# Unit 0's b_x projection and short convolution moved among the head's pairs

## The chip, the cores and the metric

The kernel runs on all 8 cores of one Trainium2 chip. Each core takes one of the 8 prompt sequences (2048 tokens, width 1024) and 16 of the 128 single-token samples, with no communication. The time is device microseconds of the slowest core; lower is better.

## The reference, cut to what matters

One layer of a hybrid decoder. The input is normalised and projected to five streams; one pair of streams goes through a gated 31-tap convolution (group A), one stream through a 4-tap convolution and a gated linear recurrence (group B). Both are mixed back.

```python
u = _rmsnorm(h, g_norm)
z = u @ w_in                       # 1024 -> 5 x 1024
a_val, a_glu, a_gate, b_x, b_gate = split(z)
v = a_val * sigmoid(a_glu)
v, new_a = _causal_dwconv(v, buf_a, w_dw_a, b_dw_a)        # 31 taps
v = silu(_layernorm(v, ln_g, ln_b)) * silu(a_gate)
xb, new_b = _causal_dwconv(b_x, buf_b, w_conv_b, b_conv_b) # 4 taps
yb, h_last = _rglru(xb, h0, w_r, b_r, w_i, b_i, lam)       # gates from xb, then a scan
yb = yb * silu(b_gate)
h = h + concat([v, yb]) @ w_out
h = h + (p @ w_pe) * sigmoid(h @ w_pg)
y = _rmsnorm(h, g_final)
```

## The kernel before, in words

Channels lie on the 128 partitions. The sequence is cut into NT = 4 tiles of 512 tokens and the 1024 channels into 8 chunks c. A projection of one chunk and tile is eight matmuls of 128x128 by 128x512 (line 427, or lines 597 and 599 in a pair). Weights w_in come as 40 pieces into a ring of 8 slots; cast(n) (line 1224) is GpSimd's DMA for the n-th piece in order of first use. The order starts 0, 8, 1, 9, 24, 32, 2, 10, so cast(4) brings w_in[24], the weights of b_x chunk 0, cast(5) those of b_gate chunk 0, cast(6) and cast(7) those of the first units of group A in the loop.

Each engine has its order written out by hand, and the engines meet in semaphores. Two parts matter here.

*The head.* For each tile t the x tile is squared on ScalarE (sq_x), summed over channels (GpSimd and VectorE add_sq, TensorE xstat), turned into a scale on ScalarE (root_x, line 685), and VectorE writes the scaled tile uT in eight steps (uT_scale, line 929; the instructions are line 932). TensorE fills the time with pairs: a_pair(c, nt) (line 589) does value and glu projection of chunk c = 0 or 1 and tile nt, sixteen matmuls, waiting for each of the eight steps of uT when c is 0. ScalarE then takes tanh (tanh_glu, line 714) and VectorE the product (glu, line 971).

*The loop over 32 units* u = 4c + nt of group B. On TensorE a unit has bx(u + 1), conv_b(u), up to two units of group A (a_unit) and of its convolution (conv_a), gates(u), and the projection bg(u). For unit 0 the line that leads to gates(0) is: bx(0) on TensorE; bx_copy(0) on ScalarE (line 711) from PSUM into bxt; taps_b(0) on GpSimd, two of the four taps as two TENSOR_SCALARs and an add (lines 1253, 1257, 1261), while conv_b(0) does the other two as matmuls on TensorE (line 452); xb_bias(0) on VectorE, which adds both (line 951) and copies to bf16 (line 958); gates(0) on TensorE (lines 470 and 472). In units without a_unit, unit 0 above all, TensorE has little to do between conv_b and gates.

In the kernel before, all of unit 0 comes behind the head: TensorE's order ends a_pair(0,3), a_pair(1,3), bx(0), then the loop with bx(1), conv_b(0), gates(0), bg(0), and bx(2), conv_b(1), then the a_units of unit 1. GpSimd's order is add_sq(1), diag_b(0), add_sq(2), cast(4), load_wri(0), add_sq(3), load_taps(0), cast(5), load_taps(1), cast(6), cast(7), load_taps(2), load_taps(3), load_wri(1), diag_b(1), taps_b(0), then the loop, which begins with cast(8) to cast(11). PSUM banks are given out in turn, seven of them, at each projection.

Of the kernel before, what the change touches and what calls it, by code (L numbers as in the profile page):

```python
# [10 lines left out]
ALU = mybir.AluOpType  # L11
# [8 lines left out]
TN = 512  # L20
# [67 lines left out]
def build_nc():  # L88
# [222 lines left out]
    with ExitStack() as es:  # L311
# [68 lines left out]
        def _(pe):  # L380
# [59 lines left out]
            def bx(u):  # L440
                inproj(24 + u // 4, u % 4, ("bx", u), e_bx)

            def conv_b(u):
                c, nt = divmod(u, 4)
                pe.wait_ge(p_dB, c + 1)
                pe.wait_ge(a_bx, u + 1)
                if u == 0:
                    pe.wait_ge(p_zero, 2)
                ps = bank(("cb", u))
                kb = 2 if u < U_4T else KB  # L450
                for k in range(kb):
                    i = pe.matmul(ps[:], lhsT=diagB[c % 2][:, k, :], rhs=bxt[:, nt * TN + k:nt * TN + k + TN], start=(k == 0),  # L452
                                  stop=(k == kb - 1))
                i.then_inc(e_cb, 1)
# [134 lines left out]
            def a_pair(c, nt):  # L589
                nv, ng = POS[c], POS[8 + c]  # L590
                pe.wait_ge(*piece_in(nv))
                pe.wait_ge(*piece_in(ng))
                ps_v, ps_g = bank(("av", c, nt)), bank(("ag", c, nt))
                for kc in range(8):
                    if c == 0:
                        pe.wait_ge(v_uT, 8 * nt + kc + 1)
                    iv = pe.matmul(ps_v[:], lhsT=slot_of(nv)[:, kc * 128:(kc + 1) * 128], rhs=uT[:, kc, nt * TN:(nt + 1) * TN],  # L597
                                   start=(kc == 0), stop=(kc == 7))
                    ig = pe.matmul(ps_g[:], lhsT=slot_of(ng)[:, kc * 128:(kc + 1) * 128], rhs=uT[:, kc, nt * TN:(nt + 1) * TN],  # L599
                                   start=(kc == 0), stop=(kc == 7))  # L600
                iv.then_inc(e_av, 1)
                ig.then_inc(e_ag, 1)
                if nt == NT - 1:
                    sample_in(nv, M_AV + c * NS)
                    sample_in(ng, M_AG + c * NS)
# [6 lines left out]
            a_pair(0, 1)  # L612
            xstat(2)
            a_pair(1, 1)
            a_pair(0, 2)
            xstat(3)
            a_pair(1, 2)
            a_pair(0, 3)
            a_pair(1, 3)
            bx(0)  # L620
            for u in range(NU):
                late = u >= U_ST
                if u == 26:
                    pe.wait_ge(v_smp, V_S["v2"])
                if u < NU - 1 and not late:
                    bx(u + 1)
                conv_b(u)
                if u < NU - 1 and late:
                    bx(u + 1)
                if u == NU - 1:  # L630
                    gate(0)
                    gate(1)
                    held.update(n for n in last if last[n][0] == "gt")
                if u == U_ST:
                    channel_stats()
                for c, nt in A_AT[u]:
                    a_unit(c, nt)
                for i_ in CONV_AT[u]:
                    conv_a(i_)
                gates(u)  # L640
                inproj(32 + u // 4, u % 4, ("bg", u), e_bg)
# [34 lines left out]
        def _(act):  # L676
# [24 lines left out]
            def bx_copy(u):  # L701
                c, nt = divmod(u, 4)
                act.wait_ge(e_bx, u + 1)
                ps = bank_of[("bx", u)]
                if nt == 3:
                    act.activation(out=stB[:, c, :], in_=rq(ps[:])[:, 1:4, 127:128].rearrange("p a b -> p (a b)"),
                                   func=AF.Copy).then_inc(a_stB, 1)
                if u >= 3:
                    act.wait_ge(e_cb, u - 2)
                    act.wait_ge(p_cb, min(u - 2, U_4T))  # L710
                act.activation(out=bxt[:, 3 + nt * TN:3 + (nt + 1) * TN].rearrange("p (q r) -> p q r", r=4),
                               in_=ps[:].rearrange("p (r q) -> p q r", r=4), func=AF.Copy).then_inc(a_bx, 1)

            def tanh_glu(c, nt):
                k = A_NO[(c, nt)]
                act.wait_ge(e_ag, k + 1)
                if k >= 2:
                    act.wait_ge(v_v, k - 1)
                act.activation(out=th[k % 2][:], in_=bank_of[("ag", c, nt)][:], func=AF.Tanh, scale=0.5).then_inc(a_th, 1)  # L719
# [101 lines left out]
            root_x(2)  # L821
            sq_x(3)
            tanh_glu(1, 1)
            tanh_glu(0, 2)
            root_x(3)
            tanh_glu(1, 2)
            tanh_glu(0, 3)
            tanh_glu(1, 3)
            act.wait_ge(v_dec, 3)
            bx_copy(0)  # L830
            for u in range(NU):
                if u < NU - 1:
                    bx_copy(u + 1)
# [94 lines left out]
        def _(dve):  # L928
# [18 lines left out]
            def xb_bias(u):  # L947
                dve.wait_ge(e_cb, u + 1)
                if u < U_4T:
                    dve.wait_ge(p_cb, u + 1)  # L950
                    dve.tensor_tensor(out=xb[u % 4][:], in0=bank_of[("cb", u)][:], in1=xb[u % 4][:], op=ALU.add).then_inc(v_xb, 1)
                else:
                    dve.tensor_scalar(out=xb[u % 4][:], in0=bank_of[("cb", u)][:], scalar1=vcol(V_BCB, u // 4), scalar2=None,
                                      op0=ALU.add).then_inc(v_xb, 1)
                dve.wait_ge(v_xb, u + 1)
                if u >= 2:
                    dve.wait_ge(e_i, u - 1)
                dve.tensor_copy(out=xb16[u % 2][:], in_=xb[u % 4][:]).then_inc(v_xb16, 1)
# [125 lines left out]
            glu(0, 2)  # L1084
            uT_scale(3, range(8))
            glu(1, 2)
            glu(0, 3)
            glu(1, 3)
            for u in range(NU):
                xb_bias(u)  # L1090
                if u == 25:
                    dve.wait_ge(a_smp, A_S["ths"])
                    dve.scalar_tensor_tensor(out=vs[:], in0=ths[:], scalar=1.0, in1=s8(psM[:, M_AV:M_AV + 128]), op0=ALU.add,
                                             op1=ALU.mult).then_inc(v_smp, 1)
                    dve.wait_ge(v_smp, V_S["v2"])
                    dve.tensor_scalar(out=vs[:], in0=vs[:], scalar1=0.5, scalar2=None, op0=ALU.mult).then_inc(v_smp, 1)
                if u >= 2:
                    lru(u - 2)
                if u == U_ST:
                    dve.wait_ge(a_msq, 1)  # L1100
                    dve.tensor_tensor(out=rstd[:], in0=bank_of[("e2",)][:], in1=mean2[:], op=ALU.subtract).then_inc(v_var, 1)
                if u == NU - 1:
                    for n in range(4):
                        center(n)
                for c, nt in A_AT[u]:
                    glu(c, nt)
                for i_ in CONV_AT[u]:
                    gather_stats(i_)
                b_first(u)
                bg_silu(u)  # L1110
                if u == U_ST:
                    dve.wait_ge(v_stA, 8)
                    dve.tensor_scalar(out=stA[:], in0=stA[:], scalar1=0.5, scalar2=None, op0=ALU.mult).then_inc(v_stA2, 1)
# [109 lines left out]
        def _(pool):  # L1223
# [23 lines left out]
            def taps_b(u):  # L1247
                c, nt = divmod(u, 4)
                pool.wait_ge(a_bx, u + 1)
                if u >= 4:  # L1250
                    pool.wait_ge(v_mixB, u - 3)
                    pool.wait_ge(v_hb, u - 2)
                pool.tensor_scalar(out=xb[u % 4][:], in0=bxt[:, nt * TN + 3:nt * TN + 3 + TN], scalar1=wcb_sb[:, c, 3:4],  # L1253
                                   scalar2=vcol(V_BCB, c), op0=ALU.mult, op1=ALU.add).then_inc(p_c3, 1)
                if u > 0:
                    pool.wait_ge(p_cb, u)
                pool.tensor_scalar(out=tap, in0=bxt[:, nt * TN + 2:nt * TN + 2 + TN], scalar1=wcb_sb[:, c, 2:3], scalar2=None,  # L1257
                                   op0=ALU.mult).then_inc(p_c2, 1)
                pool.wait_ge(p_c3, u + 1)
                pool.wait_ge(p_c2, u + 1)  # L1260
                pool.tensor_tensor(out=xb[u % 4][:], in0=xb[u % 4][:], in1=tap, op=ALU.add).then_inc(p_cb, 1)  # L1261

            def add_sq(t):
                q = xsq[t % 2]
# [62 lines left out]
            pool.wait_ge(d_id, 16)  # L1327
            pool.wait_ge(d_cst, 16)
            diag_b(0)
            add_sq(2)  # L1330
            cast(4)
            load_wri(0)
            add_sq(3)
            load_taps(0)
            cast(5)
            load_taps(1)
# [3 lines left out]
            load_taps(3)  # L1340
            load_wri(1)
            diag_b(1)
            taps_b(0)
            for u in range(NV):
                if u > 0:
                    for i_ in (CONV_AT[u - 1] if u < NU else []):
# [222 lines left out]
```

## Time and profile before

| | us |
|---|---|
| median of 3 runs | 656.09 |
| lowest, highest | 655.1, 656.19 |
| the profiled execution | 654.51 |
| its span on the slowest core (core 2) | 653.0 |
| spans of the 8 cores | 647.8 to 653.0 |
| TensorE busy | 603.3 (92% of the span) |
| VectorE, ScalarE, GpSimd busy | 426.7, 368.6, 276.5 |
| mean granted TensorE clock, cores | 0.972 to 0.981 |

The span is the time from the first to the last instruction of a core; the execution's time is 1.5 us more. In a timeline row stand start, duration, engine, line, operation, output and inputs, shapes and how many instructions are merged; in brackets the idle time before it and what ended that. Overlapping matmuls each show 0.38 us, though they follow one another more closely.

### The profile page before, as it was taken

How to read it: one execution, taken by the hardware profiler on the slowest of the kernel's cores; microseconds unless marked ns; L12 is line 12 of the kernel's file. 1: busy time of each engine (PE TensorE's matmuls, PEld its weight loads, DVE VectorE, ACT ScalarE, POOL GpSimd, SP SyncE). 2: the span in 40 equal slices, each digit the busy share in tenths (PEclk: the TensorE clock that was granted, in tenths of full speed). 3: DMA queues.
4: the chain of work that ended last, by engine and by line, in shares of the span. 5: the costliest groups of instructions: out<-in, count | busy, mean ns of one | idle time of the engine just before them, and what ended most of it. 6: DMA issues, size and time to landing. Idle time of an engine off the chain costs nothing.

```text
span 653.0 us, 11098 instructions; the slowest of 8 cores (647.8 to 653.0 us)
## 1 busy us (share of the span) xinstructions
PE 603.3 (92%) x3138; PEld 272.6 (42%) x3138; DVE 426.7 (65%) x642; ACT 368.6 (56%) x586; POOL 276.5 (42%) x297
## 2 busy tenths in 40 slices
PE   3789799999999999999989879999999999999891
PEld 1233344444444444444434334444444444445340
DVE  1567247777778778787798878763284683564574
ACT  3585246686666856667688888761154353342352
POOL 1244636767767767676412489944300000000000
PEclk9989799999999999999999999999999999899896
DMA  8957614524546237361452678879921601850203
GB/s 177 291 149 102 116 22 79 96 45 66 110 64 102 36 58 118 60 104 28 85 92 40 107 145 151 157 166 178 282 70 17 225 2 26 161 182 1 101 34 133
DMA packets 41930, 68.18 MB, mean 104 GB/s; under 512 B 6960, under 2 KB 20656, under 8 KB 40832
## 3 DMA queue, kind: packets, MB, share of 16 engines
q0 software_dynamic: 19616, 28.88, 29.9%
q1 hardware_dynamic: 22256, 38.59, 20.4%
q8 instruction: 28, 0.46, 0.3%
q14 instruction: 30, 0.25, 0.1%
HBM read 79.15 MB, written 10.83 MB: 138 GB/s over the span
## 4 chain that ended last, share of the span: by engine, by line
PE 75%; DVE 8%; issue 5%; ACT 5%; DMA 4%; POOL 1%; DVEq 1%; ACTq 0%; SPq 0%; POOLq 0%
PE psg L427 27%; PE psg L462 8%; PE psg L489 7%; PE psg L514 7%; PE psg L512 6%; PE psg L525 6%; DMA xf<-xT_p 3%; PE psg L597 2%; PE psg L599 2%; PE psg L452 2%; PE psg L529 2%; DVE hb L1053 1%; PE psg L470 1%; DVE xb L1007 1%; PE psg L472 1%
## 5 line engine op out<-in xcount | busy, mean ns | idle before, releaser
L427 PE MATMUL psg<-uT,ring 128*128 128x512 bf16 x896 | 207.5, 382 | 0.0
L427 PEld LDWEIGHTS psg<-uT,ring 128*128 128x128 bf16 x896 | 87.0, 98 | 104.1 <-issue 4.3
L462 PE MATMUL psg<-vI,T 128*128 128x512 bf16 x288 | 66.8, 378 | 0.0
L514 PE MATMUL psg<-mixB,cvb 128*128 128x512 bf16 x256 | 63.8, 394 | 0.0
L1253 POOL TENSOR_SCALAR xb<-bxt,cst_sb 128x512 f32<-128x512 bf16 x24 | 35.4, 1475 | 65.0 <-DVE xb L1007 49.6
L489 PE MATMUL psg<-uT,ring 128*128 128x512 bf16 x256 | 57.7, 387 | 4.3 <-DVE ret L1024 2.8
L1276 POOL TENSOR_TENSOR asq<-aa 128x512 f32<-128x512 f32 x32 | 33.3, 1042 | 65.2 <-ACT aa L740 65.2
L1030 DVE TENSOR_TENSOR hb<-psg,hb 128x512 f32<-128x512 f32 x32 | 22.0, 687 | 47.1 <-PE psg L512 33.6
L775 ACT ACTIVATE mixB<-hb 128x512 bf16<-128x512 f32 x24 | 15.1, 629 | 62.7 <-DVE hb L1030 62.7
L719 ACT ACTIVATE th<-psg 128x512 f32<-128x512 f32 x32 | 19.1, 597 | 48.9 <-PE psg L427 43.0
L462 PEld LDWEIGHTS psg<-vI,T 128*128 128x128 bf16 x288 | 27.5, 97 | 32.9
L1282 POOL TENSOR_TENSOR cv<-cv,accQ 128x512 f32<-128x512 f32 x32 | 39.6, 1266 | 2.9 <-DVE cv L1017 2.8
L489 PEld LDWEIGHTS psg<-uT,ring 128*128 128x128 bf16 x256 | 25.1, 99 | 35.9 <-issue 7.7
L514 PEld LDWEIGHTS psg<-mixB,cvb 128*128 128x128 bf16 x256 | 25.5, 101 | 31.9 <-issue 5.0
L1257 POOL TENSOR_SCALAR cv<-bxt,cst_sb 128x512 f32<-128x512 bf16 x24 | 38.4, 1601 | 0.0
L1013 DVE SCALAR_TENSOR_TENSOR mixB<-xb,thg 128x512 bf16<-128x512 f32 x32 | 35.5, 1110 | 4.2 <-DVE xb L1007 4.2
L726 ACT ACTIVATE cv<-psg,cst_sb 128x512 f32<-128x512 f32 x32 | 21.9, 685 | 23.5 <-PE psg L462 23.0
L982 DVE TENSOR_TENSOR accC<-cv,accC 128x512 f32<-128x512 f32 x31 | 25.8, 831 | 13.6 <-ACT cv L726 13.5
L1007 DVE TENSOR_TENSOR_SCAN xb<-aa,xb,xb 128x512 f32<-128x512 f32 x24 | 30.8, 1284 | 5.8 <-DVE xb L1002 5.8
L1261 POOL TENSOR_TENSOR xb<-xb,cv 128x512 f32<-128x512 f32 x24 | 32.3, 1345 | 3.6
L512 PE MATMUL psg<-cvb,wox 128*128 128x512 bf16 x128 | 32.8, 379 | 0.0
L994 DVE SCALAR_TENSOR_TENSOR thg<-thg,psg 128x512 f32<-128x512 f32 x32 | 22.0, 687 | 15.7 <-ACT thg L746 15.5
(219 smaller groups left out, 1132.6 us busy)
## 6 DMA issues: line engine op xcount, KB each, us to landing
ring<-w_in POOLq DMA_DIRECT2D x40, 256.0 KB, 7.3
T<-taps POOLq DMA_DIRECT2D x32, 288.0 KB, 5.0
xf<-xT_p SPq DMA_DIRECT2D x8, 1024.0 KB, 13.0
hb<-xT_p SPq DMA_DIRECT2D x32, 256.0 KB, 10.9
yT_p<-hb SPq DMA_DIRECT2D x32, 256.0 KB, 2.3
vI<-vch SPq DMA_DIRECT2D x32, 128.0 KB, 2.8
cvb<-cvb SPq DMA_DIRECT2D x28, 128.0 KB, 3.6
cvb<-w_out POOLq DMA_DIRECT2D x12, 256.0 KB, 5.0
```

The lines of the kernel that those rows point to most:

```text
L427: i = pe.matmul(ps[:], lhsT=w[:, kc * 128:(kc + 1) * 128], rhs=uT[:, kc, nt * TN:(nt + 1) * TN], start=(kc == 0), stop=(kc == 7))
L462: i = pe.matmul(ps[:], lhsT=T[i_ % NT_T][:, dq, :], rhs=vI[:, g, dq:dq + TN], start=(dq == 0), stop=(dq == 8))
L489: i = pe.matmul(ps[:], lhsT=slot_of(p)[:, kc * 128:(kc + 1) * 128], rhs=uT[:, kc, nt * TN:(nt + 1) * TN], start=(kc == 0), stop=(kc == 7))
L512: i = pe.matmul(rq(ps[:]), lhsT=wo(kc, m), rhs=vT(kc, s), start=(k == 0), stop=(k == 15))
L514: i = pe.matmul(ps[:], lhsT=wo(kc, m), rhs=mixB[:, kc - 8, s * TN:(s + 1) * TN], start=(k == 0), stop=(k == 15))
L525: i = pe.matmul(ps[:], lhsT=wpg(kc, m), rhs=h16(s, kc), start=(kc == 0), stop=(kc == 7))
L1007: dve.tensor_tensor_scan(out=h[:], data0=aa[u % 2][:], data1=h[:], initial=xb[(u - 1) % 4][:, TN - 1:TN] if nt > 0 else 0.0, op0=ALU.mult, ...
L1013: dve.scalar_tensor_tensor(out=rq(mixB[:, c, nt * TN:(nt + 1) * TN]), in0=nat(h[:]), scalar=0.5, in1=rq(thg[u % 2][:]), op0=ALU.mult, op1= ...
L1253: pool.tensor_scalar(out=xb[u % 4][:], in0=bxt[:, nt * TN + 3:nt * TN + 3 + TN], scalar1=wcb_sb[:, c, 3:4], scalar2=vcol(V_BCB, c), op0=AL ...
L1257: pool.tensor_scalar(out=tap, in0=bxt[:, nt * TN + 2:nt * TN + 2 + TN], scalar1=wcb_sb[:, c, 2:3], scalar2=None, op0=ALU.mult).then_inc(p_ ...
L1276: pool.tensor_tensor(out=a2[u % 2][:], in0=aa[u % 2][:], in1=aa[u % 2][:], op=ALU.mult).then_inc(p_a2, 1)
L1282: pool.tensor_tensor(out=cv[:, n, :], in0=cv[:, n, :], in1=rstd[:], op=ALU.mult).then_inc(p_mul, 1)
```

## The change

bx(0) is put ahead of a_pair(0,2), conv_b(0) ahead of a_pair(0,3), bx_copy(0) behind tanh_glu(1,1), xb_bias(0) behind glu(1,2). On GpSimd taps_b(0) goes behind add_sq(3), ahead of load_taps(0), and cast(4) ahead of add_sq(2). The scratch of taps_b(0) becomes xb[1], since its old one lies in memory that the x tiles hold in the head; so taps_b(1) waits for taps_b(0) before its first write.

```diff
@@ tensor engine @@
             a_pair(1, 1)
+            bx(0)
             a_pair(0, 2)
             xstat(3)
             a_pair(1, 2)
+            conv_b(0)
             a_pair(0, 3)
             a_pair(1, 3)
-            bx(0)
             for u in range(NU):
...
-                conv_b(u)
+                if u > 0:
+                    conv_b(u)
@@ scalar engine @@
             tanh_glu(1, 1)
+            bx_copy(0)
             tanh_glu(0, 2)
...
-            bx_copy(0)
@@ vector engine @@
             glu(1, 2)
+            xb_bias(0)
             glu(0, 3)
             glu(1, 3)
             for u in range(NU):
-                xb_bias(u)
+                if u > 0:
+                    xb_bias(u)
@@ gpsimd, taps_b @@
                 pool.wait_ge(a_bx, u + 1)
+                if u == 1:
+                    pool.wait_ge(p_cb, 1)
...
-                if u > 0:
+                if u > 1:
                     pool.wait_ge(p_cb, u)
-                pool.tensor_scalar(out=tap, ...
+                t_ = xb[1][:] if u == 0 else tap
+                pool.tensor_scalar(out=t_, ...
@@ gpsimd, order @@
             diag_b(0)
+            cast(4)
             add_sq(2)
-            cast(4)
             load_wri(0)
             add_sq(3)
+            taps_b(0)
             load_taps(0)
...
             diag_b(1)
-            taps_b(0)
```

## Rows read from the trace of the kernel before

**Rows 1.** The page, chain that ended last, share of the span by engine
```profile
PE 75%; DVE 8%; issue 5%; ACT 5%; DMA 4%; POOL 1%; DVEq 1%; ACTq 0%; SPq 0%; POOLq 0%
```

**Rows 2.** Timeline of TensorE, core 2, 66 to 89 us: start, duration, instruction
```profile
66.42 3.61 PE L427 MATMUL psg<-uT,ring 128*128 128x512 bf16 x16
69.87 0.60 PE L452 MATMUL psg<-bxt,diagB 128*128 128x512 bf16 x2
74.61 0.58 PE L470 MATMUL psg<-xbh,wri 128*128 128x512 bf16 x1 [4.14 <-DVE xbh L958]
...
75.42 6.20 PE L427 MATMUL psg<-uT,ring 128*128 128x512 bf16 x16
...
81.88 7.07 PE L427 MATMUL psg<-uT,ring 128*128 128x512 bf16 x32
```

**Rows 3.** Timeline of VectorE, core 2, 56 to 75 us
```profile
56.23 5.36 DVE L932 SCALAR_TENSOR_TENSOR uT<-xf,cst_sb,psg 128x512 bf16<-128x512 f32 x8 [2.38 <-ACT psg L692]
...
73.02 0.69 DVE L951 TENSOR_TENSOR xb<-psg,xb 128x512 f32<-128x512 f32 x1 [5.13 <-POOL xb L1261]
```

**Rows 4.** Timeline of GpSimd, core 2, 29 to 73 us
```profile
29.71 0.62 POOL L1244 TENSOR_TENSOR diagB<-identb,cst_sb 128x256 bf16<-128x256 bf16 x1
...
49.84 1.27 POOL L1270 TENSOR_TENSOR xsq<-xsq,xsq 128x512 f32<-128x512 f32 x1
...
51.62 0.54 POOL L1227 DMA_DIRECT2D ring<-w_in  x1
...
71.65 1.26 POOL L1261 TENSOR_TENSOR xb<-xb,cv 128x512 f32<-128x512 f32 x1
```

**Rows 5.** Timeline of ScalarE, core 2, 35 to 69 us
```profile
35.27 4.27 ACT L683 ACTIVATE xsq<-xf 128x512 f32<-128x512 f32 x8
...
52.34 0.60 ACT L719 ACTIVATE th<-psg 128x512 f32<-128x512 f32 x1 [0.27 <-PE psg L599]
...
54.25 0.20 ACT L688 ACTIVATE xsqs<-ones 128x1 f32<-128x1 f32 x1
54.86 0.58 ACT L690 ACTIVATE psg<-psg 128x512 f32<-128x512 f32 x1 [0.41 <-PE psg L413]
...
68.41 0.60 ACT L711 ACTIVATE bxt<-psg 128x512 bf16<-128x512 f32 x1 [1.48 <-PE psg L427]
```

**Rows 6.** Windows, core 2: length, busy by engine, then granted clock, DMA share, GB/s
```profile
79.00:80.00 1.00, 1.00 (x4) 0.29 (x2) 0.17 (x1) 0.60 (x1) 0.80 (x1) 0.50 1.16 209
```

**Rows 7.** Windows, core 2, loop: PE, PEld, DVE, ACT, POOL busy, clock, DMA
```profile
98.00:318.00 220.00, 220.00 (x1176) 101.85 (x1174) 171.24 (x233) 146.51 (x226) 150.20 (x145) 1.00 0.46 75
```

**Rows 8.** Timeline of TensorE, core 4, matmuls behind its first gates
```profile
77.95 4.74 PE L427 MATMUL psg<-uT,ring 128*128 128x512 bf16 x16
```

**Rows 9.** Timeline of TensorE, core 2, pairs (0,2) and (0,3), first and last
```profile
47.16 0.38 PE L597 MATMUL psg<-uT,ring 128*128 128x512 bf16 x1
...
51.81 0.38 PE L599 MATMUL psg<-uT,ring 128*128 128x512 bf16 x1
...
58.05 0.38 PE L597 MATMUL psg<-uT,ring 128*128 128x512 bf16 x1
...
61.95 0.38 PE L599 MATMUL psg<-uT,ring 128*128 128x512 bf16 x1
```

**Rows 10.** DMA issues, 40 to 46 and 50 to 56 us: KB each, us to landing
```profile
ring<-w_in POOLq DMA_DIRECT2D x1, 256.0 KB, 3.7
...
ring<-w_in POOLq DMA_DIRECT2D x3, 256.0 KB, 11.0
```

**Rows 11.** Operations on tile xf, core 2: ns min/median/max, first to last start
```profile
L1441 SPq DMA_DIRECT2D xf<-xT_p x6: 328/544/739, 15.4 to 18.4; - x6
...
DMA to landing us min/median/max: 7.7/13.0/21.3
```

**Rows 12.** Spans and mean granted clocks of two cores
```profile
core 2: 653.0 us, clock 0.972
...
core 4: 651.3 us, clock 0.978
```

## What I expected, before the changed kernel was run

> **What bounds the kernel now.** I read the chain of waits first: 75% of what ended last is TensorE [rows 1]. A change pays only if it takes something out of TensorE's own line. So I read TensorE's instructions in order of time around the head's end, then what the other engines do there.
>
> In that stretch TensorE works through the pairs of the tiles, then bx(0) and bx(1) (16 matmuls from 66.42 us), conv_b(0) (two from 69.87 us), and then stands for 4.14 us before the first gate matmul at 74.61 us, released by VectorE's copy xb16 [rows 2]. The releaser's own line leads back: the copy follows VectorE's bias add at 73.02 us, which had waited 5.13 us for GpSimd [rows 3]; GpSimd's last of three steps runs from 71.65 to 72.91 us, and it could not begin before ScalarE had copied bx(0) at 68.41 us [rows 4, 5]. So after the last pair a serial line ScalarE, GpSimd, VectorE, TensorE is exposed, with only bx(1) and conv_b(0) to cover it.
>
> The stand costs a second time. The 16 matmuls behind it took 6.20 us where 16 took 3.61 us before it [rows 2]; the granted clock of 79 to 80 us is 0.50, the 1.2 GHz level [rows 6]. TensorE had done nothing for four microseconds before the clock fell. The pace at the 2.4 GHz level comes from the 32 matmuls from 81.88 us: (7.07 - 0.38) / 31 = 0.216 us each, so 16 are 3.45 us.
>
> Behind this, from 98 to 318 us, TensorE is busy 220.00 of 220.00 us at clock 1.00, while VectorE has 171 and GpSimd 150 [rows 7]. Nothing there could swallow a shift: what TensorE gains before 98 us moves the whole loop forward. I take the stalls behind 318 us to be local ones between engines, which move with it; that is an assumption of mine, tested by the trace after.
>
> **The change, part by part** (core 2, the slowest, in the profiled execution).
>
> 1. The stand. conv_b(0) gives TensorE free at 69.87 + 2 x 0.216 = 70.30 us; gates start at 74.61 us: 4.31 us. In the new order gates(0) stands behind bx(1) alone, and xb_bias(0) is placed behind glu(1,2). I follow its inputs. bx(0) ends about 48.9 us. ScalarE's copy takes 0.60 us [rows 5] and comes behind tanh_glu(1,1), ending about 52.7 us. taps_b(0) has its three steps in 72.91 - 69.01 = 3.9 us [rows 4, 5], so it ends about 56.6 us. conv_b(0) will be done about 58.8 us. VectorE finishes uT_scale(3) at 56.23 + 5.36 = 61.59 us [rows 3], a little later after the change (part 4), then glu(1,2), bias add 0.69 us and copy: xb16 is there about 63.8 us. TensorE comes to gates(0) about 68.4 us. Over 4 us of margin: the stand goes whole, **-4.31 us**.
>
> 2. The clock. From 74.61 to 81.88 us TensorE did 2 + 16 + 2 = 20 matmuls, 20 x 0.216 = 4.31 us worth, in 7.27 us: 2.96 us lost at the lower level. Without a stand before it, the row just ahead (16 in 3.61 us) is what I expect: **-2.96 us**. This term varies by core: on core 4 the same 16 matmuls took 4.74 us, not 6.20 us [rows 8], so there it is about 1.5 us.
>
> 3. What leaves the line behind the pairs: eight matmuls of bx(0) and two of conv_b(0), 10 x 0.216 = **-2.16 us**.
>
> 4. What comes back earlier. bx(0), 1.73 us, now stands ahead of pair (0,2). That pair ran from 47.16 to 51.81 + 0.22 = 52.03 us, 4.87 us for 3.45 us of matmuls, because it is fed tile by tile by uT_scale(2) [rows 9]. 1.42 us of bx(0) fall into those gaps; **+0.30 us** remains. It passes through xstat(3) to root_x(3), at 54.86 us now, 55.16 us then. ScalarE is no later: its new 0.60 us copy goes where it stood 0.27 us idle and will stand 0.30 us longer, and the small Ln at 54.25 us, moved by about 0.35 us, still ends before 55.16 us [rows 5]. conv_b(0), 0.43 us, stands ahead of pair (0,3), which ran from 58.05 to 62.17 us, 4.12 for 3.45 [rows 9]: start 58.78 us, matmuls done 62.23 us, but uT_scale(3) sets 62.47 us. It costs nothing beyond the 0.30 us. If the cover of both pairs were gone, the price would be all 2.16 us.
>
> 5. GpSimd's queue. cast(4) goes before add_sq(2), into an idle stretch behind diag_b(0) at 29.71 us. taps_b(0) goes behind add_sq(3), which ends at 51.1 us, waits for the copy at 52.7 us and ends about 56.6 us. All that is queued behind it is about 5.5 us later: four tap loads, cast(5), (6), (7), load_wri(1), diag_b(1). cast(5) was sent at 51.62 us [rows 4], now about 57.2 us. The three casts of that batch had a median of 11.0 us to landing [rows 10]: piece 5 lands by about 68.2 us, and bg(0) wants it at 68.9 us. Pieces 6 and 7 (sent at 58.2 and 58.7 us) land about 69 to 71 us and are wanted at 72.8 and 74.5 us. The taps are wanted from 79.7 us. Cost 0; upper bound the batch's slowest kind, 14 us or so for piece 5, a wait of 2 us; below zero is excluded, as nothing of it comes sooner. In the other direction casts 8 to 11 no longer stand behind taps_b(0) and go out from about 63 us.
>
> 6. Piece 4. bx(0) wants it at 47.16 us, not 66.42 us. It is sent at about 30.4 us instead of 40.4 us, where it took 3.7 us in idle DMA engines [rows 10]. Now it shares them with the x tiles, sent from 15.4 to 18.4 us, the slowest with 21.3 us to landing [rows 11]: all x is in by 39.7 us, so piece 4 is in by 39.7 + 3.7 = 43.4 us even if it gets nothing until then. Cost 0, margin 3.8 us.
>
> A rule speaks against this. The Trainium skill, DMA: Bandwidth & Descriptors, Queues, rings and completion order, says each DMA engine takes turns between the queues that have work for it, packet by packet. By it the piece does not wait for x; x waits for the piece. How much that is in this kernel I take from rows below, as a rival.
>
> **The sum:** -4.31 - 2.96 - 2.16 + 0.30 = **-9.1 us** on core 2. Directly: bx(1) starts at 66.72 us, then 8 + 2 + 8 + 8 + 2 = 28 matmuls, 6.05 us, to 72.8 us where 81.88 us stands now. Core 4 loses 1.5 us less to its clock: -7.7 us. Their spans, 653.0 and 651.3 us [rows 12], become 643.9 and 643.6 us. The profiled execution, 654.51 us, would be 645.4 us. The median of the runs shown is 656.09 us, 1.6 us above it, and I don't know which core set it; a gain of 7.7 gives 648.4, of 9.1 gives 647.0. I take **647.6 us**.
>
> **Rivals.**
> - *A late weight piece takes the stand's place.* taps_b(0) holds back the batch of loads; if piece 5 or 7 takes 14 us, bg(0) or the first a_unit waits about 2 us. For it: the median of 11.0 us leaves 0.7 us. Against it: the casts stand early in the batch, and the median is of all three. Time 647.6 + 2.1 = about 649.7 us, more with some clock.
> - *Piece 4 slows the x tiles* (turn-taking between the queues). The piece can hold x back by no more than the 3.7 us it took with the engines to itself [rows 10]. It counts only where ScalarE then waits for x: sq_x(2), eight squares from 35.27 us, began and ran without a wait [rows 5], and sq_x(3) comes only behind it and a tanh, more than 6 us after all x is in. So only a slip of tile 2 could count. Taken at half, 647.6 + 1.8 = 649.4 us.
> - *The gain is smaller still or nil:* the gates' input is late for another reason (a bank, ScalarE's order), or the clock falls anyway somewhere in the head. If the stand stays and only part 3 is won, 656.1 - 1.9 = 654.2 us; with clock and half the stand kept, about 651.
> - *Slower.* The place is bx(0) ahead of pair (0,2). TensorE takes its queue in order, so if piece 4 has not landed at 47.16 us the pairs, uT and everything behind wait. Each microsecond beyond costs one. To end 0.2% slower it has to eat 9.1 + 1.3 us and so land after 57.6 us, 27 us after it was sent, or later than any x transfer here took (21.3 us for 1 MB behind five others). At 28 us: about 657.7 us.
>
> **How the numbers follow.** Chances: forecast 0.78, late piece 0.09, x slowed 0.04, smaller gain 0.05 (a third of it near nothing), slower 0.02, and 0.02 for a gain above 9.1 us. Forecast's own spread 646.0 to 649.0 us: the clock's term between 1.5 and 3.0 us and the 1 us between the runs shown. The range 645.6 to 650.6 us takes in late piece and slowed x, leaving about one in ten out. About 0.2% (1.3 us) is what a measurement of this kernel tells from no change. Faster by more: 0.95; within: 0.03; slower: 0.02.
>
> **What would show it.** In the changed kernel's trace TensorE should have no wait before the first gate matmul, 16 matmuls behind it in 3.6 us, clock 1.00 from 45 us to 98 us, pair (0,2) ending 0.3 us later and then nothing but the order of the diff; the a_unit matmuls at 81.88 us should begin near 72.8 us. GpSimd's first T load should go out near 56.6 us. A wait for DMA on ring at bx(0), bg(0) or the first a_unit would show rivals one, two or four. I am wrong if the gate matmul still waits for xb16, if the clock falls in the head though TensorE is fed, or if less of the shift is left at 318 us than at 98 us.

## The result, and the profile after

| | before | after |
|---|---|---|
| median of 4 runs each, us | 655.66 | 645.85 |
| lowest to highest | 655.10 to 656.19 | 644.64 to 647.32 |
| the profiled execution (span of its slowest core) | 654.51 (653.0) | 646.39 (644.9) |

The ratio is 0.9851, with a 95% interval of 0.9827 to 0.9876: 1.2 to 1.7% faster. Measured again beside the experiments it was 0.9880 (0.9862 to 0.9898). The two intervals overlap between 0.9862 and 0.9876, a gain of some 8 to 9 us. In some executions of either kernel the cores of one die showed a lower granted clock (0.81 on cores 4 to 7 of an execution of the changed kernel that took 747.97 us), and those are left out of the ratios.

The slowest core after is core 4, so it is set against core 4 before. First TensorE's timeline of the changed kernel, core 4: start, duration, instruction, in brackets the idle time before it. Line 410 begins an xstat, 452 is a short convolution, 470 the first gate, 427 a projection.

```profile
42.61 1.02 PE L410 MATMUL psg<-xsq,ones 128*128 128x512 f32 x2
...
48.64 1.89 PE L427 MATMUL psg<-uT,ring 128*128 128x512 bf16 x8
...
53.82 1.02 PE L410 MATMUL psg<-xsq,ones 128*128 128x512 f32 x2
...
59.85 0.59 PE L452 MATMUL psg<-bxt,diagB 128*128 128x512 bf16 x2
...
69.94 0.38 PE L470 MATMUL psg<-xbh,wri 128*128 128x512 bf16 x1
...
70.37 3.62 PE L427 MATMUL psg<-uT,ring 128*128 128x512 bf16 x16
...
74.26 7.07 PE L427 MATMUL psg<-uT,ring 128*128 128x512 bf16 x31
```

The same moments of the kernel before, core 4 (its first row behind the gates stands in [rows 8]):

```profile
43.66 1.02 PE L410 MATMUL psg<-xsq,ones 128*128 128x512 f32 x2
...
54.56 1.02 PE L410 MATMUL psg<-xsq,ones 128*128 128x512 f32 x2
...
82.96 1.24 PE L427 MATMUL psg<-uT,ring 128*128 128x512 bf16 x5
```

The gate matmul at 69.94 us has no bracket: it waited for nothing, where 4.14 us stood in [rows 2]. The 16 matmuls behind it take 3.62 us, where [rows 2] had 6.20 us and [rows 8] 4.74 us. The clock's row says the same for the whole stretch, windows on core 4 (length; PE, PEld, DVE, ACT, POOL busy; granted clock; DMA):

```profile
46.00:98.00 52.00, 51.48 (x266) 23.81 (x270) 30.71 (x47) 31.58 (x52) 30.00 (x33) 1.00 0.53 89
```

**A ruler for the stage.** The cores reach the same instruction up to four microseconds apart: xstat(2) of the kernel before begins at 39.54 us on core 1 and at 43.66 us on core 4. So I measure each core from its own xstat(2), the first row above, to its first a_unit matmul, the last row: on core 4, 82.96 - 43.66 = 39.30 us before, 74.26 - 42.61 = 31.65 us after. Over the eight cores the stage was 39.16 to 40.75 us before (core 2 the longest, mean 39.58) and is 31.64 to 31.65 us after on every one. That is 7.9 us in the mean and 9.1 us on core 2. Ahead of the mark nothing is lost either: xstat(2) begins at 41.1 us in the mean before and at 40.7 us after. From the a_unit matmul to the end of the span the cores need 569.4 us in the mean before and 569.5 us after: as far as these two profiles can tell, nothing is given back. But single cores lie between 567.3 and 571.5 us there, and in the second profiled execution of the changed kernel the mean was 567.9 us, so this holds to a microsecond or two and no closer. The time of a run is that of the unluckiest of eight, so 1 us between two kernels can't be read from the median, while it can from the ruler.

VectorE and GpSimd of the changed kernel, core 4: the bias add and copy for unit 0, then piece 4, the third step of taps_b(0), and the first loads behind it.

```profile
63.90 0.68 DVE L953 TENSOR_TENSOR xb<-psg,xb 128x512 f32<-128x512 f32 x1
64.68 0.43 DVE L960 CAST xbh<-xb 128x512 bf16<-128x512 f32 x1
```
```profile
31.31 0.60 POOL L1231 DMA_DIRECT2D ring<-w_in  x1
...
56.70 1.26 POOL L1268 TENSOR_TENSOR xb<-xb,xb 128x512 f32<-128x512 f32 x1
57.91 0.60 POOL L1242 DMA_DIRECT2D T<-taps  x1
58.51 0.54 POOL L1231 DMA_DIRECT2D ring<-w_in  x1
```

xb16 is ready at 65.1 us and wanted at 69.9 us. The add waits for nothing, where [rows 3] showed 5.13 us for GpSimd.

### The profile page after: what moved, and what is told of

It reads as the page before. It is cut to its first block, busy times and chain, and to the rows that moved or that the text cites. A ratio compares the mean times of both kernels' runs of the same rounds, so it can differ in the third digit from the quotient of the medians.

```text
span 644.9 us, 11041 instructions; the slowest of 8 cores (638.6 to 644.9 us)
## 1 busy us (share of the span) xinstructions
PE 595.0 (92%) x3081; PEld 272.9 (42%) x3138; DVE 427.2 (66%) x642; ACT 368.4 (57%) x586; POOL 276.0 (43%) x297
## 4 chain that ended last, share of the span: by engine, by line
PE 74%; DVE 8%; issue 6%; ACT 5%; DMA 4%; DVEq 1%; POOL 1%; ACTq 0%; SPq 0%; POOLq 0%
PE psg L427 26%; PE psg L462 8%; PE psg L489 7%; PE psg L514 7%; PE psg L512 7%; PE psg L525 6%; DMA xf<-xT_p 3%; PE psg L599 2%; PE psg L452 2%; PE psg L597 2%; PE psg L529 2%; DVE hb L1055 1%; PE psg L470 1%; DVE xb L1009 1%; DMA ring<-w_in 1%
## 5 line engine op out<-in xcount | busy, mean ns | idle before, releaser
L427 PE MATMUL psg<-uT,ring 128*128 128x512 bf16 x875 | 203.0, 379 | 1.2
L514 PE MATMUL psg<-mixB,cvb 128*128 128x512 bf16 x245 | 62.1, 394 | 0.8 <-issue 0.2
L489 PE MATMUL psg<-uT,ring 128*128 128x512 bf16 x249 | 57.0, 386 | 5.0 <-DVE ret L1026 3.2
L1264 POOL TENSOR_SCALAR cv<-bxt,cst_sb 128x512 f32<-128x512 bf16 x23 | 36.2, 1573 | 0.0
L784 ACT ACTIVATE thp<-psg 128x512 f32<-128x512 f32 x32 | 19.1, 597 | 29.1 <-PE psg L525 29.1
```

The lines of the kernel that those rows point to most:

```text
L427: i = pe.matmul(ps[:], lhsT=w[:, kc * 128:(kc + 1) * 128], rhs=uT[:, kc, nt * TN:(nt + 1) * TN], start=(kc == 0), stop=(kc == 7))
L489: i = pe.matmul(ps[:], lhsT=slot_of(p)[:, kc * 128:(kc + 1) * 128], rhs=uT[:, kc, nt * TN:(nt + 1) * TN], start=(kc == 0), stop=(kc == 7))
L514: i = pe.matmul(ps[:], lhsT=wo(kc, m), rhs=mixB[:, kc - 8, s * TN:(s + 1) * TN], start=(k == 0), stop=(k == 15))
L1264: pool.tensor_scalar(out=t_, in0=bxt[:, nt * TN + 2:nt * TN + 2 + TN], scalar1=wcb_sb[:, c, 2:3], scalar2=None, op0=ALU.mult).then_inc(p_c ...
```

## The experiments

Each was timed in the same session as the kernel before. "Stage" is the ruler above. Differences in us from ratios are taken of 655 us.

| run | what is different | ratio to before (95%) | stage, us |
|---|---|---|---|
| before | | 1 | 39.16 to 40.75 |
| x_after | the changed kernel | 0.9880 (0.9862 to 0.9898) | 31.64 |
| x_fill | before, stand filled with matmuls | 0.9958 (0.9944 to 0.9973) | 37.70 to 37.72 |
| x_stand | changed, stand put back | 0.9979 (0.9967 to 0.9991) | 38.27 to 39.52 |
| x_conv | changed, conv_b(0), xb_bias(0) late | 0.9912 (0.9899 to 0.9926) | 34.23; one core 35.92 |
| x_gap | changed, bx(0) ahead of pair (1,2) | 0.9863 (0.9845 to 0.9882) | 32.84 to 33.34 |
| x_cast4 | changed, piece 4 sent as before | 0.9884 (0.9849 to 0.9919) | 31.64 |
| x_taps | changed, taps_b(0) behind the loads | 0.9854 (0.9816 to 0.9892) | 31.64 |
| x_late5 | changed, casts 5 to 7 last in their batch | 0.9953 (0.9937 to 0.9969) | 31.65 to 39.21 |

**The changed kernel again** (x_after).

> The changed kernel again, beside the experiments. My theory: the gain is the stand (4.3 us), the clock behind it (1.5 to 3.0 us by core) and 1.9 us of matmuls that now fill gaps of the pairs, so a ratio near 0.985 to 0.988, and a first gate matmul that waits for nothing.

Measured: 0.988, the first gate matmul without a wait on all eight cores. The ruler gives 31.64 us as in the first session.

**The clock's term alone** (x_fill). Order and stand stay as before; TensorE is only kept at work in it. The matmuls go into the bank that the gates then overwrite.

```diff
             def gates(u):
                 c = u // 4
+                ps = bank(("r", u))
+                if u == 0:
+                    for k in range(18):
+                        pe.matmul(ps[:], lhsT=slot_of(4)[:, k % 8 * 128:(k % 8 + 1) * 128],
+                                  rhs=uT[:, k % 8, 0:TN], start=True, stop=True)
                 pe.wait_ge(v_xb16, u + 1)
                 pe.wait_ge(d_wri[c % 2], 32 * (c // 2 + 1))
-                ps = bank(("r", u))
```

> The kernel before with 18 idle matmuls (3.9 us, written into the bank that the gates overwrite) put into the stand ahead of gates(0): the order of all else stays, only the clock's term is taken out. My theory: the stand remains as time, the 16 matmuls behind it take 3.6 us, and the kernel gains the clock's term alone, 1.5 to 3.0 us, to about 653.5 us. Rival (the clock is no term of its own, the fall would have come anyway): 655.7 us, no change.

Measured: 0.42% (0.27 to 0.56%), 2.8 us faster than before, and 39.58 - 37.71 = 1.9 us in the mean of the stages. TensorE's timeline of x_fill, core 4 (line 470 is the fill here, 473 the first gate):

```profile
68.28 3.83 PE L470 MATMUL psg<-uT,ring 128*128 128x512 bf16 x17
72.27 0.38 PE L473 MATMUL psg<-xbh,wri 128*128 128x512 bf16 x1 [0.16 <-issue]
...
72.70 3.62 PE L427 MATMUL psg<-uT,ring 128*128 128x512 bf16 x16
```

No useful work was moved and no wait shortened, and the 16 matmuls went from 4.74 us [rows 8] to 3.62 us. The clock is a term of its own. The rival of no change falls.

**The stand put back** (x_stand).

```diff
             def gates(u):
                 c = u // 4
                 pe.wait_ge(v_xb16, u + 1)
+                if u == 0:
+                    pe.wait_ge(p_cb, 2)
```

> The changed kernel, but gates(0) also waits for GpSimd's taps_b(1), which ends about 4.9 us behind the moment at which TensorE is ready: the stand is put back, all else stays moved. My theory: the stand's 4.9 us and the clock's 1.5 to 3.0 us come back, 6.4 to 7.9 us, to 652 to 654 us. Rival (slack in the loop absorbs part of a shift): 646 to 650 us.

Measured: 0.9979 against 0.9880, 6.5 us back. TensorE's timeline, core 2:

```profile
72.35 0.59 PE L472 MATMUL psg<-xbh,wri 128*128 128x512 bf16 x1 [5.01 <-POOL xb L1270]
...
73.15 5.46 PE L427 MATMUL psg<-uT,ring 128*128 128x512 bf16 x16
```

The stage is 6.6 to 7.9 us longer than the changed kernel's: 5.2 us of it up to the gate on each core, and 1.5 to 2.7 us behind it. The rival, slack in the loop that swallows a shift, falls. With x_fill this closes the sum from both ends.

**Only bx(0) and its taps early** (x_conv).

```diff
             a_pair(1, 2)
-            conv_b(0)
             a_pair(0, 3)
...
-                if u > 0:
-                    conv_b(u)
+                conv_b(u)
...
             glu(1, 2)
-            xb_bias(0)
             glu(0, 3)
...
-                if u > 0:
-                    xb_bias(u)
+                xb_bias(u)
```

> The changed kernel with conv_b(0) and xb_bias(0) back at their old places; bx(0), its copy and taps_b(0) stay early. My theory: TensorE does conv_b(0) behind bx(1) (0.43 us), then stands for VectorE's add and copy, about 1.4 us; no fall of the clock after so short a stand: plus 1.9 us, about 647.8 us. Rival (any stand brings the lower clock): plus 3.4 to 4.9 us, 649 to 651 us.

Measured: 0.9912 against 0.9880, 2.1 us slower; in the stage 34.23 - 31.64 = 2.6 us where I had 1.9. The stand is 2.0 us, not 1.4. VectorE's timeline of x_conv, core 4, and TensorE's gates:

```profile
69.19 0.69 DVE L951 TENSOR_TENSOR xb<-psg,xb 128x512 f32<-128x512 f32 x1 [1.03 <-PE psg L452]
69.99 0.58 DVE L958 CAST xbh<-xb 128x512 bf16<-128x512 f32 x1
```
```profile
68.42 0.60 PE L452 MATMUL psg<-bxt,diagB 128*128 128x512 bf16 x2
71.01 0.38 PE L470 MATMUL psg<-xbh,wri 128*128 128x512 bf16 x1 [1.99 <-DVE xbh L958]
```

My 1.4 us left too little for what lies around VectorE's two instructions: from the end of the convolution's last matmul to the add 0.17 us (69.02 to 69.19), from add to copy 0.11 us, a copy of 0.58 us instead of 0.43 us (GpSimd worked on line 1260 meanwhile; that this is the reason is not shown), and 0.44 us from copy to gate. So the chain took 1.99 us for 1.27 us of busy time. The rival says that any stand brings the lower clock. On seven cores 2.0 us did not. On core 6 it did, with the same stand:

```profile
68.62 0.38 PE L470 MATMUL psg<-xbh,wri 128*128 128x512 bf16 x1 [1.99 <-DVE xbh L958]
...
69.05 5.30 PE L427 MATMUL psg<-uT,ring 128*128 128x512 bf16 x16
```

Theory and rival each hold for some cores. In the stands of 4.1 us (kernel before) and 5.0 us (x_stand) all eight cores fell.

**bx(0) where there are no gaps** (x_gap).

```diff
             a_pair(1, 1)
-            bx(0)
             a_pair(0, 2)
             xstat(3)
+            bx(0)
             a_pair(1, 2)
...
-            bx_copy(0)
             tanh_glu(0, 2)
             root_x(3)
+            bx_copy(0)
```

> The changed kernel with bx(0) one place later, behind xstat(3) and ahead of pair (1,2), which is not fed step by step (its copy on ScalarE moves behind root_x(3)). It tests the term that bx(0) falls into the gaps of pair (0,2). My theory: pair (0,2) is again 10.90 us from xstat(2) to xstat(3) as before the change, but bx(0)'s 1.73 us are then paid ahead of pair (0,3), whose gaps of 0.67 us are mostly taken by conv_b(0): from xstat(2) to the a_units of unit 1, 32.8 us instead of 31.64, about 1.2 us slower, 647 us. Rival (the place of bx(0) within the head does not matter): 31.64 us.

Measured: the stage is 32.84 to 32.86 us on six cores, 1.20 us longer, 32.95 us on core 3 and 33.34 us on core 1, and xstat(2) to xstat(3) is 10.90 us again, where the changed kernel has 11.21. The whole run's ratio, 0.9863, can't show that. So it does matter where in the head bx(0) stands: most of its 1.73 us costs nothing only because pair (0,2) is fed step by step. The other 0.50 us of core 1 is a late weight piece, at its first a_unit matmul:

```profile
74.36 2.97 PE L427 MATMUL psg<-uT,ring 128*128 128x512 bf16 x13 [0.34 <-DMA ring<-w_in]
```

The later bx(0) makes taps_b(0) later too, and with it the loads queued behind it on GpSimd: piece 6 was sent at 62.6 us and had 11.5 us to landing, so it was there at 74.1 us and wanted at 73.86 us.

**Piece 4 sent as before** (x_cast4).

```diff
             diag_b(0)
-            cast(4)
             add_sq(2)
+            cast(4)
             load_wri(0)
```

> The changed kernel with cast(4) back behind add_sq(2). My theory: piece 4 is sent about 40.4 us and lands 3.7 us later, at 44 us, ahead of bx(0) at 47 us: no change against the changed kernel (645.8 us), and no wait of TensorE ahead of bx(0). Rival (the earlier sending is needed for the gain): bx(0) waits for the ring, and each microsecond of it costs one, up to 7 us if the landing takes the batch's 11 us.

Measured: stage 31.64 us, no wait at bx(0), ratio 0.9884. DMA issues, first of x_cast4 on core 6, then of the changed kernel on core 4:

```profile
ring<-w_in POOLq DMA_DIRECT2D x1, 256.0 KB, 3.7
```
```profile
ring<-w_in POOLq DMA_DIRECT2D x1, 256.0 KB, 10.3
```

Sent at 40.0 us it took 3.7 us; sent at 31.3 us, beside the x tiles, 10.3 us. The two cores have different marks, so the landings are counted from each core's own xstat(2), behind which bx(0) begins at 6.03 us: the changed kernel's piece is in 0.1 to 1.7 us ahead of the mark, that of x_cast4 2.5 to 3.3 us behind it. It lands about 4 us sooner for 10 us of earlier sending, and both are before bx(0). This part of the change is worth nothing here.

**taps_b(0) behind the loads** (x_taps).

```diff
             add_sq(3)
-            taps_b(0)
             load_taps(0)
...
             diag_b(1)
+            taps_b(0)
             for u in range(NV):
```

> The changed kernel with taps_b(0) behind the tap loads, the casts and diag_b(1), so that nothing of that batch is held back. My theory: taps_b(0) then ends about 60.5 us, still ahead of xb_bias(0) at 62.5 us, and the batch lands 5.4 us sooner where nobody waited for it: no change (645.8 us). Rival (the batch held back costs something hidden, a wait for a piece on some core): 1 to 2 us faster.

Measured: stage 31.64 us on every core, ratio 0.9854; its interval of 0.9816 to 0.9892 holds the changed kernel's ratio. The time can't exclude the rival of 1 to 2 us. The traces can, for TensorE: from 60 to 110 us it waits for no DMA on any core, in either order. Nobody waited for the batch that the change holds back.

**How near the late piece was** (x_late5).

```diff
             load_taps(0)
-            cast(5)
             load_taps(1)
-            cast(6)
-            cast(7)
             load_taps(2)
             load_taps(3)
             load_wri(1)
+            cast(5)
+            cast(6)
+            cast(7)
```

> The changed kernel with cast(5), (6), (7) behind all four tap loads and load_wri(1): piece 5 comes last but two in the batch. From the batch's duration of 15 us for nine transfers it lands about 69.5 to 70 us where bg(0) wants it at 68.9 us. My theory: a wait of 0.5 to 2 us at bg(0), 646.5 to 648 us, by which the margin of the changed kernel's own order is measured. Rival (the margin is wider than I took it): no wait, 645.8 us.

Measured: 0.9953 against 0.9880, 4.8 us slower: a miss by more than double. The cores part in two. TensorE's timeline, core 4, then core 1, then core 2:

```profile
73.00 6.24 PE L427 MATMUL psg<-uT,ring 128*128 128x512 bf16 x16 [4.78 <-DMA ring<-w_in]
```
```profile
74.14 5.30 PE L427 MATMUL psg<-uT,ring 128*128 128x512 bf16 x16 [3.80 <-DMA ring<-w_in]
```
```profile
72.17 3.61 PE L427 MATMUL psg<-uT,ring 128*128 128x512 bf16 x16 [3.44 <-DMA ring<-w_in]
```

Cores 1, 2, 4 and 6 waited 3.0 to 4.8 us, cores 3 and 5 lost 0.25 and 0.35 us, cores 0 and 7 nothing. Piece 5 took 14.0 us to landing on core 4 and 9.3 us on core 3. I had worked with one core's speed. And I had left out that such a wait can bring the lower clock: 2.6 of core 4's 7.6 us are that (6.24 - 3.62). It did so behind the waits of 4.78 us and 3.80 us, and not on cores 2 and 6, which had waited 3.44 and 3.01 us and did the next 16 matmuls in 3.61 us. With x_conv, where 2.0 us was enough on one core, this says that the length of a stand alone does not decide.

## Why the prediction was right, and where a term was off

Forecast 647.6 us, measured 645.85 us. That is 0.25 us above the lower end of the range and just below the forecast's own 646.0 to 649.0, and four runs of the changed kernel lay between 644.64 and 647.32 us: that the median fell inside is in part luck. The mechanism does not hang on it. Point by point:

1. *The stand, -4.3 us.* Shown: gone on all cores, and x_stand brings it back. My chain for xb16 is right to the step: I had it 4.6 us ahead of TensorE, it is 4.8 us (65.1 against 69.9).
2. *The clock, -3.0 us on core 2, about 1.5 us on core 4.* From the first gate to the a_unit the changed kernel needs 4.32 us; before, core 2 needed 3.0 us more, core 4 1.5 us, the others 1.4 to 1.7 us. Shown by x_fill, which wins 1.9 us in the mean with nothing else changed, and by x_stand.
3. *Matmuls moved, -2.16 + 0.30 us.* Shown: xstat(2) to xstat(3) went from 10.90 to 11.21 us, and x_gap, which takes the gaps away, pays 1.2 us more. conv_b(0) cost nothing: from xstat(3) to the first matmul of pair (1,3) it is 10.54 us before (core 2) and after (core 4).
4. *The sum.* 9.13 us on core 2 against 40.75 - 31.64 = 9.11; 7.7 us on core 4 against 7.65. It arrives at the end, as the 569.4 and 569.5 us say, within the one or two microseconds that the profiles resolve; so far my assumption on the stalls behind 318 us held in the mean.
5. *The held-back batch, 0 us, margin 0.7 us for piece 5.* The zero is right, the margin was mis-sized. In the changed kernel on core 4 piece 5 is sent at 58.5 us and has 7.1 us to landing, so it is there at 65.6 us and wanted at 70.4: 4.8 us (4.1 us on core 1, the least of the eight). Piece 6 has 4.5 us in hand on core 4. The 11.0 us that I took from [rows 10] is the median of three casts that stand in one queue behind each other, and piece 5 is the first of them. The rival of the late piece got 0.09 on too thin a margin; x_late5 shows that its mechanism is real, and its price is higher than my 2 us. x_gap shows the same in small: there the batch goes out 4.6 us later behind the mark of core 1, and piece 6 comes 0.2 us too late.
6. *Piece 4.* I had it in by 43.4 us at the latest, with 3.8 us in hand. It lands at 41.6 us, 7.0 us ahead of bx(0) in that execution. But it did not come behind x, as my bound had it: it came beside it. The packets that the DMA engines of core 4 moved from 37 to 39 us (queue, packets, MB, share; q1 is the queue of x, q0 that of GpSimd's casts):

```profile
q1 hardware_dynamic: 59, 0.39, 67.6%
q0 software_dynamic: 57, 0.12, 37.2%
```

From 31 to 35 us there are only packets of q1, from 36 to 40 us about as many of each. This agrees with the rule that the prediction cites from the Trainium skill, DMA: Bandwidth & Descriptors, Queues, rings and completion order: each engine takes turns between the queues that have work for it, packet by packet. The piece took 10.3 us instead of 3.7, and x was slowed in turn, as the rival said: the slowest x transfer took 22.8 us in the mean of the cores, against 21.4 us before and 21.0 us in x_cast4. It cost nothing: sq_x(2) of the changed kernel, core 4, follows without an idle time, and xstat(2) begins no later.

```profile
36.33 4.27 ACT L685 ACTIVATE xsq<-xf 128x512 f32<-128x512 f32 x8
```

7. *The price of the slower rival* was added up wrongly. A piece that lands 28 us after 30.4 us is 11.2 us late, which takes away the 9.1 us and 2.1 us more: 658.2 us, not 657.7.

The 1.75 us between forecast and median were in none of these steps. 0.43 us of them are the kernel before, whose median of four is 655.66 us where I had reckoned from 656.09 us. As for the rest, the forecast gain was 8.5 us, the first session's interval is 8.1 to 11.3 us, the second's 6.7 to 9.0 us. What varies is the rest of the kernel, 567 to 571 us by core and execution, and which core is last. That length goes with the granted clock. Two cores of the changed kernel's profile:

```profile
core 4: 644.9 us, clock 0.975
core 6: 641.1 us, clock 0.986
```

From the a_unit matmul on they need 570.6 and 567.3 us. In the two profiles of the changed kernel every core with a mean clock of 0.985 or more needs 567.2 to 568.5 us, every core at 0.977 or less 570.6 to 570.9 us. Which waits bring the clock down there I did not isolate.

## What to carry to other kernels

When an engine's queue has a stand, look for work already in its queue whose inputs are ready much earlier, and put it where the engine is fed step by step: there it costs only what the gaps don't hold. Count a stand of four microseconds or more on TensorE twice, as time and as the lower clock behind it; all of that length brought it here, while shorter ones did on some cores only. And read a landing time per transfer and per core, since a median over transfers that queue behind each other says little about the first one; for stages, measure from a core's own mark rather than by the run's time.

## What was not expected of the hardware

- The same stand of 2.0 us lowered the clock on one core of eight in x_conv and not on the other seven; the fallen core paid 1.7 us for 16 matmuls (5.30 against 3.62 us).
- Stands of 3.0 and 3.4 us lowered it on neither of two cores in x_late5, while 3.8 us did.
- The same batch of loads, in the same kernel, is served at different speed by core: piece 5 of x_late5 had 9.3 us to landing on core 3 and 14.0 us on core 4. It goes by pairs. Of cores 0 and 1, 2 and 3, 4 and 5, 6 and 7, the one that reached its xstat(2) later had the slower piece 5: 7.1 to 7.8 us against 4.6 to 5.0 us in the changed kernel, and so in the kernel before (7.2 to 7.9 against 4.7 to 5.0 us). Why is not shown.
- A transfer of 256 KB sent ten microseconds sooner into busy DMA engines landed only four microseconds sooner.
